# A hybrid decoder layer on eight cores: weight blocks fetched in pairs, rows of 16 KB, 2 MB a transfer

## The chip, the cores and the metric

One Trainium2 chip, all 8 of its NeuronCores. Every core runs the same program on its own share of the tokens and reads its own copy of all weights from HBM. The metric is the device time of the slowest core, in microseconds (us); lower is better. Before the change it is 973.08 us, the median of three runs.

## What is computed

One layer with two halves, all in float32. With `x` of 512 tokens by 2048, and `c` a vector of 2048:

```python
mod = jax.nn.silu(c) @ w_ada[layer] + b_ada[layer]          # six vectors of 2048
sh1, sc1, g1, sh2, sc2, g2 = split(mod, 6)
u = x * (1.0 + sc1) + sh1
y = token_mixer(u, positions, w_in, w_gla_gate, ..., w_out) # gated linear attention | dilated attention
x = layer_norm(ALPHA * x + (1.0 + g1) * y, ln1_g, ln1_b)
u = x * (1.0 + sc2) + sh2
y = conv_ffn(u, w_up, conv_w, conv_b, w_down)               # 2048 -> 2 x 5632 -> 2048
x = layer_norm(ALPHA * x + (1.0 + g2) * y, ln2_g, ln2_b)
```

The weights are what is large: `w_ada` 2048 x 12288, `w_in`, `w_out`, `w_up` 2048 x 11264 and `w_down` 5632 x 2048, over 300 MB together. Each core has 64 tokens of its own (and two before them), so each weight is read once per core and used on few columns.

## The kernel before

**Blocks.** The weights come as 293 blocks of 1 MB: 128 partitions, 2048 floats (8 KB) each. There are two kinds. 96 "ada" blocks hold one 128-row tile each of the transposed `w_ada`; VectorE (DVE) multiplies a block by `silu(c)` and sums along the row, in one instruction (L859), and is then done with it. 197 "w" blocks hold two halves of 1024 columns of the matmul weights; the first eight of them (`w_first`) are 1824 floats wide and not 2048. For each half, ScalarE (ACT) writes a rounded copy `wH` (L594) and DVE the remainder `wL = raw - wH` (L851), and TensorE (PE) then does three matmuls with each tile (L1156). When DVE has written the second half's `wL`, the block's buffer is free. So it is always DVE that frees a buffer, in the order of its own program.

**The order.** `make_plan` writes one list of steps, `PLAN`; every engine walks through it and does the steps that are its own. `RING_BLOCKS` is the order in which blocks are first used in it, and the order in which they are fetched. Blocks are called by their number in it here, 0 to 292. Up to 160 belong to the projections, to attention and to the output projection; from 161 (`FFN_BLOCK`) on all are "w" blocks of the feed-forward part.

**The ring.** The blocks go through 5 buffers, block n into buffer n mod 5. From block 161 on three more buffers (`more`) join, that lie over tiles which are free once the first half is over: their first fetch waits for the semaphore `y_step` to reach 8, which DVE's last step of the output projection (`y`, L1060 and L1063) sets. SyncE (SP) issues all fetches from one queue, in order:

```python
if BEFORE[n] is not None:                                  # the block that had this buffer
    sp.wait_ge(*freed(RING_BLOCKS[BEFORE[n]]))
elif SLOTS[n] >= RING:
    sp.wait_ge(S["y_step"], 8)
...
sp.dma_start(ring[SLOTS[n]][:, 0:size], source).then_inc(landed[SLOTS[n]], 16)
```

Since SP takes its waits in order, a fetch that waits holds back all behind it. The consumers wait for their own block's landing (`block_ready`). In HBM the rows of 2048 floats lie 2240 apart (`PITCH`), rows of `w_first` without a space. The last block is fetched in two halves. Beside the ring, SP fetches 16 tiles of `x_t` (256 KB, rows of 2 KB that lie 32 KB apart), and ACT's queue 4 of `x_nat` (1 MB, rows of 8 KB that lie 32 KB apart) and constants.

Of the kernel before, what the change touches and what calls it, by code (L numbers as in the profile page):

```python
# [23 lines left out]
F32 = mybir.dt.float32  # L24
# [5 lines left out]
P = 128  # L30
D = 2048
T = 512
KT = D // P
# [271 lines left out]
RING_BLOCKS = [b for b in BLOCKS if b[0] != "x"]  # L305
BLOCK_AT = {b: n for n, b in enumerate(RING_BLOCKS)}
FFN_BLOCK = BLOCK_AT["w", FIRST_HALF["ua", 0] // 2]


def ring_slots():  # L310

    late = [(FFN_BLOCK + i) % RING for i in range(RING)] + list(range(RING, RING + MORE))
    slots, before, count, last, seen = [], [], [], {}, {}
    for n in range(len(RING_BLOCKS)):
        s = n % RING if n < FFN_BLOCK else late[(n - FFN_BLOCK) % (RING + MORE)]
        slots.append(s)
        before.append(last.get(s))
        seen[s] = seen.get(s, 0) + 1
        count.append(seen[s])
        last[s] = n  # L320
    return slots, before, count


SLOTS, BEFORE, SLOT_COUNT = ring_slots()


def split_slots():
# [13 lines left out]
ADA_RANK = {i: r for r, i in enumerate(ADA_ORDER)}  # L341


def build(nc, x_t, x_nat, c_in, pos_rows, w_first, w_stream, w_ada_t, w_gate, vec, tok_rows, span_win,
          win_mask, band_bias, eye, folds, ln_sel, ln_rows, gnorm_rows, out):
# [12 lines left out]
    wL = [sb(f"wL{s}", [P, HALF], F32R) for s in range(W_RING)]  # L358
    csil = sb("csil", [P, D], F32)
# [10 lines left out]
    gstat = sb("gstat", [Q, 2, GH], F32)  # L370
    astat = sb("astat", [Q, AH, 3], F32)
    lstat = sb("lstat", [P, 2, 8], F32)
    base = used[0]

    def over(name, shape, dt, kb):

        return sb(name, shape, dt, at=base + int(kb * 1024) // 32 * 32)
# [89 lines left out]
    landed = [nc.alloc_semaphore(f"ring{s}_in") for s in range(RING + MORE)]  # L467
    wH += [over(f"wHmore{s}", [P, HALF], F32R, kb) for s, kb in enumerate((128, 24, 56, 64))]
    wL += [over(f"wLmore{s}", [P, HALF], F32R, kb + 4) for s, kb in enumerate((128, 24, 56, 64))]
    ring += [over(f"more{s}", [P, SLOT], F32, 8 * s) for s in range(MORE)]  # L470

    def bank(b, rows=P, cols=T):
        return ps[0:rows, b, 0:cols]

    def block_source(item):
        what, i = item
        if what == "ada":
            return w_ada_t[i][:, 0:SLOT], SLOT
        if i < KT // 2:
            return w_first[i], 2 * FIRST_W  # L480
        return w_stream[i - KT // 2][:, 0:SLOT], SLOT
# [10 lines left out]

    def block_ready(item):
        n = BLOCK_AT[item]
        return landed[SLOTS[n]], 16 * SLOT_COUNT[n]

    def raw_half(h):

        slot = ring[SLOTS[BLOCK_AT["w", h // 2]]]
# [24 lines left out]
    with nc.Block() as block:  # L524

        @block.sync
        def _(sp):

            sp.dma_start(c_row[0:1, :], c_in).then_inc(S["c_in"], 16)
            sp.dma_start(vecs[:], vec).then_inc(S["const_in"], 16)  # L530
            for item in BLOCKS:
                if item[0] == "x":
                    k = item[1]
                    if k >= X_RING:
                        sp.wait_ge(S["uf_ready"], k - X_RING + 1)
# [7 lines left out]
                source, size = block_source(item)  # L543
                if n < len(RING_BLOCKS) - 1:
                    sp.dma_start(ring[SLOTS[n]][:, 0:size], source).then_inc(landed[SLOTS[n]], 16)
                else:

                    sp.dma_start(ring[SLOTS[n]][:, 0:HALF], source[:, 0:HALF]).then_inc(landed[SLOTS[n]], 16)
                    sp.dma_start(ring[SLOTS[n]][:, HALF:SLOT], source[:, HALF:SLOT]).then_inc(S["last_in"], 16)
# [276 lines left out]
        def _(dve):  # L826
            V = nc.vector
# [18 lines left out]
            for step, i in PLAN:  # L846
                if step == "prep":
                    raw, size = raw_half(i)
# [3 lines left out]
                        .then_inc(S["w_lo"], 1)  # L852
                elif step == "ada":

                    slot = ring[SLOTS[BLOCK_AT["ada", i]]]
# [3 lines left out]
                    V.tensor_tensor_reduce(out=slot[:], in0=slot[:], in1=csil[:], scale=1.0, scalar=0.0,  # L859
                                           op0=ALU.mult, op1=ALU.add, accum_out=mod[:, i:i + 1])\  # L860
                        .then_inc(S["ada_dot"], 1)
                    if i == GATE1 + KT - 1:
# [25 lines left out]
                elif step == "u":  # L888
# [10 lines left out]
                    if k >= 2:  # L899
                        dve.wait_ge(S["ul_ready"], k - 1)  # L900
                    V.scalar_tensor_tensor(out=tmp4[:, k % 2, :], in0=xs, scalar=mod[:, SCALE1 + k:SCALE1 + k + 1],  # L901
                                           in1=xs, op0=ALU.mult, op1=ALU.add).then_inc(S["uf_ready"], 1)
                elif step == "ulow":
# [3 lines left out]
                                           scalar=mod[:, SHIFT1 + k:SHIFT1 + k + 1],  # L907
                                           in1=uH[:, k, :].bitcast(F32), op0=ALU.add, op1=ALU.subtract)\
# [27 lines left out]
                elif step == "la":  # L936
# [3 lines left out]
                                           in0=ps[:, 0:4, :].rearrange("p b t -> p (b t)"), scalar=0.0,  # L940
                                           in1=tmp4[:].rearrange("p b t -> p (b t)"), op0=ALU.min, op1=ALU.subtract)\
# [26 lines left out]
                elif step == "gkey":  # L968
                    h = i
# [12 lines left out]
                elif step == "gmask":  # L982

                    h = i
# [38 lines left out]
                elif step == "z":  # L1023

                    if i < KT:
# [3 lines left out]
                                               in1=zt[:, i % 3, :], op0=ALU.mult, op1=ALU.add)\  # L1029
# [574 lines left out]
```

## Time and profile before

| what | us |
|---|---|
| median of 3 runs | 973.08 |
| the runs | 973.08, 970.29, 973.67 |
| the profiled execution: span of its slowest core, core 4 | 971.9 |
| spans of its eight cores | 963.6 to 971.9 |

| engine, core 4 | busy us | share of the span |
|---|---|---|
| PE, matmuls | 851.3 | 88% |
| DVE | 847.5 | 87% |
| ACT | 578.5 | 60% |
| DMA, packets of SP's queue | | 94.4% of 16 engines' time |

The profile gives spans of the profiled execution and not its own time with the launch; the span of 971.9 lies 1.2 us under the median and inside the three runs. Busy shares are means over stages that differ: a stretch is read by the views that split time (the slices of the page, the table of windows). In the chain of work that ended last, 45% of the span is DMA, 29% DVE, 16% PE. A DMA's share in a stretch is the part of the time in which the 16 DMA engines had a packet in hand, on the mean; a packet in hand may be waiting for HBM.

### The profile page before, as it was taken

The numbers are of one execution on the slowest core, as the hardware profiler recorded it, in microseconds if no ns is written. First come the engines' busy times: TensorE is split into PE (matmuls) and PEld (weight loads), VectorE is DVE, ScalarE is ACT, GpSimd is POOL, SyncE is SP. The second block draws the span as 40 slices with busy tenths as digits, with TensorE's granted clock in tenths as the row PEclk, the third lists the DMA queues.
The fourth block names the chain that finished last, engine by engine and source line by source line (L and its number), as shares of the span: only waits on it lengthen the run. The fifth ranks groups of instructions, "written<-read, shape, count | busy, mean of one in ns | idle before, by whom it ended". The sixth has DMA issues, their size and how long they took to land.

```text
span 971.9 us, 10749 instructions; the slowest of 8 cores (963.6 to 971.9 us)
## 1 busy us (share of the span) xinstructions
PE 851.3 (88%) x3834; PEld 563.1 (58%) x3834; DVE 847.5 (87%) x1086; ACT 578.5 (60%) x828; POOL 11.4 (1%) x7
## 2 busy tenths in 40 slices
PE   2767879999798889989999789998987999989986
PEld 1545656787455457878875456555544555545553
DVE  6888888778989999988989889988989988879887
ACT  1311212544454555647776599877876877978773
POOL 0000000000000000000000000000004000000000
PEclk9988777788799999999999989999999999999999
DMA  9999999996999999999999999999999999999993
GB/s 278 328 327 334 339 335 340 339 334 214 325 346 342 329 328 335 329 347 342 335 336 341 343 332 342 343 337 337 339 342 335 342 339 346 343 332 343 344 335 107
DMA packets 46778, 317.89 MB, mean 327 GB/s; under 512 B 5283, under 2 KB 5605, under 8 KB 9856
## 3 DMA queue, kind: packets, MB, share of 16 engines
q1 hardware_dynamic: 45074, 311.32, 94.4%
q10 hardware_dynamic: 1651, 5.89, 2.0%
q8 instruction: 31, 0.51, 0.2%
q14 instruction: 22, 0.18, 0.1%
HBM read 316.40 MB, written 0.52 MB: 326 GB/s over the span
## 4 chain that ended last, share of the span: by engine, by line
DMA 45%; DVE 29%; PE 16%; ACT 5%; issue 4%; SPq 0%; DVEq 0%; ACTq 0%
DMA ring<-w_stream 25%; PE ps L1156 16%; DVE wL L851 12%; DMA ring<-w_ada_t 11%; DMA more<-w_stream 9%; DVE ring L859 7%; DVE wLmore L851 4%; ACT wH L594 3%; ACT u2f L796 1%; DVE wsum L1001 0%; DVE kA L954 0%; DVE uL L906 0%; DVE zL L1035 0%; DVE tmp L950 0%; DVE yc L1133 0%
## 5 line engine op out<-in xcount | busy, mean ns | idle before, releaser
L851 DVE TENSOR_TENSOR wL<-ring,wH 128x1024 fp32r<-128x1024 f32 (+1 forms) x230 | 269.2, 1212 | 68.9 <-ACT wH L594 68.0
L594 ACT ACTIVATE wH<-ring 128x1024 fp32r<-128x1024 f32 (+1 forms) x230 | 231.0, 1045 | 130.1 <-DMA ring<-w_stream 101.0
L859 DVE CUSTOM_DVE_ANT_0 ring<-ring,csil 128x2048 f32<-128x2048 f32 x96 | 218.2, 2286 | 13.4 <-DMA ring<-w_ada_t 12.3
L1156 PE MATMUL ps<-uH,wH 128*128 128x512 f32 x208 | 94.9, 456 | 45.3 <-DVE uL L906 24.6
L1156 PE MATMUL ps<-uH,wL 128*128 128x512 f32 x208 | 93.0, 447 | 0.0
L1156 PE MATMUL ps<-uL,wH 128*128 128x512 f32 x208 | 92.7, 446 | 0.0
L851 DVE TENSOR_TENSOR wLmore<-ring,wHmore 128x1024 fp32r<-128x1024 f32 x68 | 85.2, 1301 | 6.9 <-ACT wHmore L594 6.4
L1156 PEld LDWEIGHTS ps<-uH,wH 128*128 128x128 f32 x208 | 45.3, 218 | 64.8 <-issue 31.3
L851 DVE TENSOR_TENSOR wLmore<-more,wHmore 128x1024 fp32r<-128x1024 f32 x64 | 75.1, 1220 | 6.0 <-ACT wHmore L594 5.9
L597 ACT ACTIVATE uH<-tmp,mod 128x512 fp32r<-128x512 f32 x16 | 11.6, 723 | 114.3 <-DVE tmp L901 114.3
L1156 PE MATMUL ps<-wHmore,u2H 128*66 128x512 f32 x176 | 72.1, 409 | 6.1 <-DVE wLmore L851 6.1
L594 ACT ACTIVATE wHmore<-ring 128x1024 fp32r<-128x1024 f32 x68 | 68.7, 1058 | 11.8 <-DMA ring<-w_stream 9.9
L594 ACT ACTIVATE wHmore<-more 128x1024 fp32r<-128x1024 f32 x64 | 64.2, 1053 | 12.5 <-DMA more<-w_stream 11.6
L1156 PE MATMUL ps<-wHmore,u2L 128*66 128x512 f32 x176 | 71.5, 406 | 0.0
L1156 PE MATMUL ps<-wLmore,u2H 128*66 128x512 f32 x176 | 71.4, 406 | 0.0
L1156 PE MATMUL ps<-wH,u2H 128*66 128x512 f32 x176 | 70.0, 398 | 1.5 <-DVE wL L851 1.5
L1156 PE MATMUL ps<-wH,u2L 128*66 128x512 f32 x176 | 70.3, 399 | 0.0
L1156 PE MATMUL ps<-wL,u2H 128*66 128x512 f32 x176 | 69.8, 397 | 0.0
L1156 PE MATMUL ps<-PT,xn 128*128 128x264 f32 x256 | 61.9, 390 | 1.6 <-ACT zt L708 1.6
L1156 PEld LDWEIGHTS ps<-PT,xn 128*128 128x128 f32 x256 | 47.6, 192 | 10.3 <-ACT zt L708 1.8
L1156 PEld LDWEIGHTS ps<-uL,wH 128*128 128x128 f32 x208 | 45.0, 217 | 12.3 <-issue 1.3
L1156 PEld LDWEIGHTS ps<-uH,wL 128*128 128x128 f32 x208 | 45.4, 218 | 11.5 <-issue 1.3
(218 smaller groups left out, 1489.4 us busy)
## 6 DMA issues: line engine op xcount, KB each, us to landing
ring<-w_stream SPq DMA_DIRECT2D x140, 1024.0 KB, 15.4
ring<-w_ada_t SPq DMA_DIRECT2D x96, 1024.0 KB, 12.2
more<-w_stream SPq DMA_DIRECT2D x48, 1024.0 KB, 20.9
ring<-w_first SPq DMA_DIRECT2D x8, 912.0 KB, 13.8
xk<-x_t SPq DMA_DIRECT2D x16, 256.0 KB, 13.7
xn<-x_nat ACTq DMA_DIRECT2D x4, 1024.0 KB, 11.2
ring<-w_stream SPq DMA_DIRECT2D x2, 512.0 KB, 19.5
out<-outf SPq DMA_DIRECT2D x2, 256.0 KB, 2.1
```

The source lines that it names most:

```text
L594: A_(split_half(i)[0][:, 0:size], raw, ACT.Copy).then_inc(S["w_hi"], 1)
L597: A_(uH[:, i, :], tmp4[:, i % 2, :], ACT.Identity, bias=mod[:, SHIFT1 + i:SHIFT1 + i + 1])\
L796: A_(u2f[:, k, :], ps[:, UT_BANK[c % 2], f * Q:(f + 1) * Q], ACT.Identity, scale=lnA[:, 0, k:k + 1], bias=lnA[:, 1, k:k + 1]).then_inc(S[" ...
L851: V.tensor_tensor(lo[:, 0:size], raw, hi[:, 0:size].bitcast(F32), ALU.subtract)\
L859: V.tensor_tensor_reduce(out=slot[:], in0=slot[:], in1=csil[:], scale=1.0, scalar=0.0, op0=ALU.mult, op1=ALU.add, accum_out=mod[:, i:i + 1])\
L1156: return nc.tensor.matmul(out_, lhsT, rhs, start=first, stop=last, skip_group_check=True)
```

## The change

Blocks that follow one another in the fetch order are put side by side in HBM, as one row of 16 KB per partition, and fetched by one transfer of 2 MB. The five buffers become three places of 2, 2 and 1 blocks, so that five blocks still come in three fetches; from block 161 on there are four places of 2 (the place of one grows over the overlaid tiles, `more4`, and a fourth, `more6`, lies wholly on them; both wait for `y_step` 8 first). A fetch waits until all earlier blocks of its place are free, and both blocks of a pair are ready when the whole pair has landed. The first group and the last are exceptions: their two blocks are fetched one by one (`alone`), the last block in halves as before. Rows of the new array `w_groups` lie 16 KB apart, with no space between; a place in it that holds a block of 1824 floats is still 2048 wide, and where such a block comes first in a pair the transfer takes the full row.

```diff
-PITCH = SLOT + 192
-RING = 5
+PAIR_SLOTS = 4
+ROOM = 5
...
-def ring_slots():
...
+def make_groups():
+    groups, n = [], 0
+    while n < len(RING_BLOCKS):
+        if n < FFN_BLOCK:
+            place = len(groups) % 3
+            size = min((2, 2, 1)[place], FFN_BLOCK - n)
+        else:
+            if n == FFN_BLOCK:
+                late = [(len(groups) + i) % 3 for i in range(3)] + [3]
+                start = len(groups)
+            place, size = late[(len(groups) - start) % 4], 2
+        alone = n == 0 or n + size == len(RING_BLOCKS)
+        groups.append((place, list(range(n, n + size)), alone))
+        n += size
+    return groups
...
+def lane(n):
+    g, cell = PLACE[n]
+    place, members, alone = GROUPS[g]
+    return cell if alone else 2 * place
...
-    ring = [sb(f"ring{s}", [P, SLOT], F32) for s in range(RING)]
+    ring = [sb(f"ring{s}", [P, (1 if s == ROOM - 1 else 2) * SLOT], F32, at=ring_at + 4 * s * SLOT)
+            for s in range(0, ROOM, 2)]
+    ring += [sb(f"more{s}", [P, 2 * SLOT], F32, at=ring_at + 4 * s * SLOT) for s in (4, 6)]
...
     def block_ready(item):
         n = BLOCK_AT[item]
-        return landed[SLOTS[n]], 16 * SLOT_COUNT[n]
+        return landed[lane(n)], 16 * LANDINGS[n]
...
-                if BEFORE[n] is not None:
-                    sp.wait_ge(*freed(RING_BLOCKS[BEFORE[n]]))
-                elif SLOTS[n] >= RING:
-                    sp.wait_ge(S["y_step"], 8)
...
+                g = PLACE[n][0]
+                place, members, alone = GROUPS[g]
+                if n == members[0]:
+                    for kind in ("ada", "w"):
+                        old = [RING_BLOCKS[m] for m in range(n) if RING_BLOCKS[m][0] == kind and PLACE[m][1] // 2 == place]
+                        if old:
+                            sp.wait_ge(*freed(old[-1]))
+                    if n >= FFN_BLOCK and place >= 2:
+                        sp.wait_ge(S["y_step"], 8)
+                    if not alone:
+                        size = (len(members) - 1) * SLOT + block_size(RING_BLOCKS[members[-1]])
+                        to = ring[place + (n >= FFN_BLOCK and place >= 2)]
+                        sp.dma_start(to[:, 0:size], w_groups[g][:, 0:size]).then_inc(landed[lane(n)], 16)
...
-    w_stream = spaced(w_stream.reshape(-1, P, SLOT))
-    w_ada_t = spaced(w_ada[0].T.reshape(6 * KT, P, D))
+    w_stream = w_stream.reshape(-1, P, SLOT)
+    w_ada_t = w_ada[0].T.reshape(6 * KT, P, D)
+    w_groups = np.zeros((len(GROUPS), P, 2 * SLOT), f32)
...
```

What SP issues changes at two places that the prediction speaks of. The first is in the projections, on SP, blocks 60 to 66 before: each row is a fetch of one block into one of the buffers `ring0` to `ring4`, and waits for `w_lo` (a "w" block's second `wL`) or `ada_dot` (an "ada" block's sum) of the block that had that buffer.

```order
L545 DMA ring0_49<-w_stream 128x2048 [waits w_lo]
L545 DMA ring1_50<-w_ada_t 128x2048 [waits ada_dot]
L545 DMA ring2_51<-w_ada_t 128x2048 [waits ada_dot]
L545 DMA ring3_52<-w_ada_t 128x2048 [waits w_lo]
L545 DMA ring4_53<-w_stream 128x2048 [waits ada_dot]
L545 DMA ring0_49<-w_ada_t 128x2048 [waits w_lo]
L545 DMA ring1_50<-w_stream 128x2048 [waits ada_dot]
```

The same blocks after the change: the pairs 60 and 61, 62 and 63, the single block 64, and the pair 65 and 66.

```order
L587 DMA ring0_71<-w_groups 128x4096 [waits w_lo,ada_dot]
L587 DMA ring2_72<-w_groups 128x4096 [waits w_lo,ada_dot]
L587 DMA ring4_73<-w_groups 128x2048 [waits w_lo,ada_dot]
L587 DMA ring0_71<-w_groups 128x4096 [waits w_lo,ada_dot]
```

Block 65 waited for block 60 alone (the sixth row before); now it waits for 60 and 61.

The second is on SP where the feed-forward part begins. Before, blocks 160 to 169: six more blocks go into the ring, 160 to 165, ahead of the first that waits for `y_step`.

```order
L545 DMA ring0_49<-w_stream 128x2048 [waits w_lo]
L545 DMA ring1_50<-w_stream 128x2048 [waits w_lo]
L545 DMA ring2_51<-w_stream 128x2048 [waits w_lo]
L545 DMA ring3_52<-w_stream 128x2048 [waits w_lo]
L545 DMA ring4_53<-w_stream 128x2048 [waits w_lo]
L545 DMA ring0_49<-w_stream 128x2048 [waits w_lo]
L545 DMA more0_160<-w_stream 128x2048 [waits y_step]
L545 DMA more1_161<-w_stream 128x2048 [waits y_step]
L545 DMA more2_162<-w_stream 128x2048 [waits y_step]
L545 DMA ring1_50<-w_stream 128x2048 [waits w_lo]
```

After: block 159 alone, block 160 alone, the pair 161 and 162, and then the pair 163 and 164, which waits for `y_step`.

```order
L587 DMA ring4_73<-w_groups 128x2048 [waits w_lo,ada_dot]
L587 DMA ring0_71<-w_groups 128x2048 [waits w_lo,ada_dot]
L587 DMA ring2_72<-w_groups 128x4096 [waits w_lo,ada_dot]
L587 DMA more4_74<-w_groups 128x4096 [waits y_step,w_lo,ada_dot]
L587 DMA ring0_71<-w_groups 128x4096 [waits w_lo,ada_dot]
L587 DMA more6_75<-w_groups 128x4096 [waits y_step]
```

Of the blocks after 160, five were fetched ahead of that wait, and now two are. DVE's own order there is the same in both programs; after the change it reads as follows, where `ring0` is block 160, `ring2` block 161, and the step `y` whose second row sets `y_step` to 8 stands behind both halves of block 161.

```order
L899 TENSOR_TENSOR wL0_53<-ring0_71,wH0_49 128x1024 [waits w_hi]
L899 TENSOR_TENSOR wL1_54<-ring0_71,wH1_50 128x1024 [waits w_hi]
L899 TENSOR_TENSOR wL2_55<-ring2_72,wH2_51 128x1024 [waits w_hi]
L899 TENSOR_TENSOR wL3_56<-ring2_72,wH3_52 128x1024 [waits w_hi]
L1108 TENSOR_TENSOR res_127<-ps,g1row_126 66x512 [waits grow_ready,w_used]
L1111 SCALAR_TENSOR_TENSOR res_127<-xn_99,res_127 66x512 [waits y_step]
```

Nothing moved on DVE; what moved is when block 161 is there, since it now lands with block 162.

## Rows read from the trace of the kernel before

**Rows 1.** The page: its span, its DMA packets, SP's queue, and three groups of issues

```profile
span 971.9 us, 10749 instructions; the slowest of 8 cores (963.6 to 971.9 us)
...
DMA packets 46778, 317.89 MB, mean 327 GB/s; under 512 B 5283, under 2 KB 5605, under 8 KB 9856
...
q1 hardware_dynamic: 45074, 311.32, 94.4%
...
ring<-w_first SPq DMA_DIRECT2D x8, 912.0 KB, 13.8
xk<-x_t SPq DMA_DIRECT2D x16, 256.0 KB, 13.7
...
out<-outf SPq DMA_DIRECT2D x2, 256.0 KB, 2.1
```

**Rows 2.** Table of windows: busy us and (instructions) by engine, clock, DMA share, GB/s

```profile
core 4: us, PE busy (x) PEld busy (x) DVE busy (x) ACT busy (x) POOL busy (x), PEclk, DMA share, GB/s
...
25.00:150.00 125.00, 96.72 (x340) 71.23 (x341) 105.05 (x132) 24.83 (x32) 0.00 (x0) 0.84 0.99 333
...
222.00:235.00 13.00, 13.00 (x52) 10.79 (x51) 10.00 (x13) 5.13 (x7) 0.00 (x0) 0.81 0.34 112
...
250.00:550.00 300.00, 274.45 (x1590) 199.00 (x1589) 275.58 (x353) 175.71 (x286) 0.00 (x0) 0.98 0.99 337
550.00:575.00 25.00, 17.05 (x72) 10.05 (x71) 18.87 (x28) 18.30 (x34) 0.00 (x0) 0.80 1.00 335
575.00:735.00 160.00, 151.77 (x641) 87.19 (x639) 142.86 (x195) 130.00 (x175) 3.77 (x1) 0.98 1.00 340
735.00:950.00 215.00, 196.69 (x816) 115.26 (x816) 190.86 (x250) 171.14 (x237) 7.40 (x3) 0.97 1.00 339
950.00:972.00 22.00, 13.69 (x47) 7.45 (x46) 16.79 (x23) 7.33 (x9) 0.00 (x0) 0.89 0.22 84
```

**Rows 3.** Chain of waits: the piece of it before the dry stretch (start, us, what)

```profile
165.70 57.91 PE ps L1156 x200
```

**Rows 4.** Timeline of SP, 217 to 239 us (start, us, what, count)

```profile
217.58 0.33 SPq L545 DMA_DIRECT2D ring<-w_stream  x1
226.04 0.33 SPq L545 DMA_DIRECT2D ring<-w_ada_t  x1
232.31 4.96 SPq L545 DMA_DIRECT2D ring<-w_stream  x3
```

**Rows 5.** Timelines of ACT, DVE and SP, 548 to 554 us

```profile
548.85 2.01 ACT L594 ACTIVATE wH<-ring 128x1024 fp32r<-128x1024 f32 x2 [1.12 <-DMA ring<-w_stream]
...
549.95 2.36 DVE L851 TENSOR_TENSOR wL<-ring,wH 128x1024 fp32r<-128x1024 f32 x2 [0.62 <-ACT wH L594]
552.23 0.68 DVE L1060 TENSOR_TENSOR res<-ps,g1row 66x512 f32<-66x512 f32 x1
552.94 0.69 DVE L1063 SCALAR_TENSOR_TENSOR res<-xn,res 66x512 f32<-66x512 f32 x1
...
553.65 1.62 SPq L545 DMA_DIRECT2D more<-w_stream  x3
```

**Rows 6.** Issues of single fetches on SP and their times to landing, first and last

```profile
L545 SPq DMA_DIRECT2D ring<-w_stream x1: 328/328/328, 322.8 to 322.8; - x1
DMA to landing us min/median/max: 5.8/5.8/5.8
...
L545 SPq DMA_DIRECT2D ring<-w_ada_t x1: 327/327/327, 463.1 to 463.1; - x1
DMA to landing us min/median/max: 6.9/6.9/6.9
```

**Rows 7.** Groups by line and form: how long DVE has one half, one ada block (busy, mean ns)

```profile
L851 DVE TENSOR_TENSOR wL<-ring,wH 128x1024 fp32r<-128x1024 f32 x214 | 252.3, 1220 | 57.4 <-ACT wH L594 56.5
L859 DVE CUSTOM_DVE_ANT_0 ring<-ring,csil 128x2048 f32<-128x2048 f32 x96 | 218.2, 2286 | 13.4 <-DMA ring<-w_ada_t 12.3 <-ACT csil L585 0.5
```

**Rows 8.** DMA queues, 300 to 400 us: packets, MB, share (q1 SP's, q10 ACT's)

```profile
q1 hardware_dynamic: 4268, 31.10, 92.0%
q10 hardware_dynamic: 294, 2.11, 6.6%
```

More of the change, by code:

```diff
@@ L307, with landings @@
 FFN_BLOCK = BLOCK_AT["w", FIRST_HALF["ua", 0] // 2]
-def ring_slots():
[L312 to L324, printed above, removed]
+def make_groups():
[13 more added lines that the diff above has]
+    return groups
+GROUPS = make_groups()
+PLACE = {}
+for g, (place, members, alone) in enumerate(GROUPS):
+    for at, n in enumerate(members):
+        PLACE[n] = (g, 2 * place + at)
+def lane(n):
+    g, cell = PLACE[n]
+    place, members, alone = GROUPS[g]
+    return cell if alone else 2 * place
+def landings():
+    seen, count = {}, {}
+    for g, (place, members, alone) in enumerate(GROUPS):
+        for s in sorted({lane(n) for n in members}):
+            seen[s] = seen.get(s, 0) + 1
+            for n in members:
+                if lane(n) == s:
+                    count[n] = seen[s]
+    return count
+LANDINGS = landings()
 def split_slots():
@@ L341, with build @@
 ADA_RANK = {i: r for r, i in enumerate(ADA_ORDER)}
-def build(nc, x_t, x_nat, c_in, pos_rows, w_first, w_stream, w_ada_t, w_gate, vec, tok_rows, span_win,
+def build(nc, x_t, x_nat, c_in, pos_rows, w_groups, w_gate, vec, tok_rows, span_win,
           win_mask, band_bias, eye, folds, ln_sel, ln_rows, gnorm_rows, out):
@@ L466, in build, with block_size @@
     x_in = [nc.alloc_semaphore(f"x{s}_in") for s in range(X_RING)]
-    landed = [nc.alloc_semaphore(f"ring{s}_in") for s in range(RING + MORE)]
+    landed = [nc.alloc_semaphore(f"ring{s}_in") for s in range(2 * PAIR_SLOTS)]
     wH += [over(f"wHmore{s}", [P, HALF], F32R, kb) for s, kb in enumerate((128, 24, 56, 64))]
     wL += [over(f"wLmore{s}", [P, HALF], F32R, kb + 4) for s, kb in enumerate((128, 24, 56, 64))]
-    ring += [over(f"more{s}", [P, SLOT], F32, 8 * s) for s in range(MORE)]
     def bank(b, rows=P, cols=T):
         return ps[0:rows, b, 0:cols]
[L475 to L481, printed above, removed]
+    def block_size(item):
+        return 2 * FIRST_W if item[0] == "w" and item[1] < KT // 2 else SLOT
     def freed(item):
@@ L494, in block_ready, with cell @@
         n = BLOCK_AT[item]
-        return landed[SLOTS[n]], 16 * SLOT_COUNT[n]
+        return landed[lane(n)], 16 * LANDINGS[n]
+    def cell(item):
+        n = BLOCK_AT[item]
+        g, at = PLACE[n]
+        at -= 2 * GROUPS[g][0]
+        place = GROUPS[g][0] + (n >= FFN_BLOCK and GROUPS[g][0] >= 2)
+        return ring[place][:, at * SLOT:(at + 1) * SLOT]
     def raw_half(h):
-        slot = ring[SLOTS[BLOCK_AT["w", h // 2]]]
+        slot = cell(("w", h // 2))
         size = FIRST_W if HALVES[h][0] == "first" else HALF
@@ L538, in _ @@
                 n = BLOCK_AT[item]
-                if BEFORE[n] is not None:
-                    sp.wait_ge(*freed(RING_BLOCKS[BEFORE[n]]))
-                elif SLOTS[n] >= RING:
-                    sp.wait_ge(S["y_step"], 8)
[L543 to L549, printed above, removed]
+                g = PLACE[n][0]
[11 more added lines that the diff above has]
+                        sp.dma_start(to[:, 0:size], w_groups[g][:, 0:size]).then_inc(landed[lane(n)], 16)
+                if alone:
+                    at = members.index(n) * SLOT
+                    to = cell(item)
+                    if n < len(RING_BLOCKS) - 1:
+                        sp.dma_start(to, w_groups[g][:, at:at + SLOT]).then_inc(landed[lane(n)], 16)
+                    else:
+                        sp.dma_start(to[:, 0:HALF], w_groups[g][:, at:at + HALF]).then_inc(landed[lane(n)], 16)
+                        sp.dma_start(to[:, HALF:SLOT], w_groups[g][:, at + HALF:at + SLOT])\
+                            .then_inc(S["last_in"], 16)
             for c in range(2):
@@ L853, in _ @@
                 elif step == "ada":
-                    slot = ring[SLOTS[BLOCK_AT["ada", i]]]
+                    slot = cell(("ada", i))
                     if ADA_RANK[i] == 0:
@@ L1494 @@
     x, w_ada, w_in, w_out, w_up, w_down = (np.asarray(a) for a in (x, w_ada, w_in, w_out, w_up, w_down))
-    def spaced(blocks):
-        out = np.zeros(blocks.shape[:2] + (PITCH,), f32)
-        out[:, :, 0:SLOT] = blocks
-        return out
     def tiles(w):
@@ L1541 @@
         at += n // 2
-    w_stream = spaced(w_stream.reshape(-1, P, SLOT))
-    w_ada_t = spaced(w_ada[0].T.reshape(6 * KT, P, D))
+    w_stream = w_stream.reshape(-1, P, SLOT)
+    w_ada_t = w_ada[0].T.reshape(6 * KT, P, D)
+    w_groups = np.zeros((len(GROUPS), P, 2 * SLOT), f32)
+    for g, (place, members, alone) in enumerate(GROUPS):
+        for at, n in enumerate(members):
+            what, i = RING_BLOCKS[n]
+            block = w_ada_t[i] if what == "ada" else w_first[i] if i < KT // 2 else w_stream[i - KT // 2]
+            w_groups[g, :, at * SLOT:at * SLOT + block.shape[1]] = block
     w_gate = np.concatenate([np.asarray(w_gla_gate)[0], np.asarray(b_gla_gate)[0][None]])
@@ L1591 @@
             "vec": own_vec, **own_constants, **shared})
-    order = ("x_t x_nat c_in pos_rows w_first w_stream w_ada_t w_gate vec tok_rows span_win win_mask "
+    order = ("x_t x_nat c_in pos_rows w_groups w_gate vec tok_rows span_win win_mask "
              "band_bias eye folds ln_sel ln_rows gnorm_rows").split()
```

7 lines of the change are left out of this document (4 added, 3 removed).

## The prediction

> **What bounds the kernel now.** I read the page first: SP's queue has a packet in hand for 94.4% of the time of the 16 DMA engines, and the core moves 317.89 MB in a span of 971.9 us [rows 1]. No compute engine comes near that (PE 88%, DVE 87%). Then the table of windows, to see whether that holds in each stage [rows 2]. The reader is to see the column DMA share: 0.99 or 1.00 from 25 to 150 us and from 250 to 950 us, at 333 to 340 GB/s, whatever PE and DVE do beside it. It is not so in two places only: from 222 to 235 us the share is 0.34, so 0.66 x 13 = 8.6 us are dry, and from 950 us on it is 0.22, the tail after the last landing, 0.78 x 22 = 17 us. (The start costs some 2 us and is the same in both kernels.) So time is an account: bytes over rate, and dry time, and tail. With 8 KB rows alone, 575 to 735 us, the rate is 340 GB/s: a 1 MB block takes 3.1 us. Since the share is 1.00 all through the feed-forward part, DMA time that is lost anywhere before is not made good there; each us dry is a us at the end.
>
> Why is it dry at 222? The chain of waits shows PE at work without a stop from 165.7 us for 57.9 us [rows 3]; DVE waits for PE there and frees no buffers, so SP issues at 217.58, then at 226.04 and 232.31 [rows 4].
>
> **The change, part by part.** What an issue itself costs SP (0.33 us, rows 4) lies beside transfers, so about 130 issues fewer are worth nothing. What is left are five terms.
>
> *More bytes.* Seven of the eight `w_first` blocks come first in a pair, and the row takes their 224 unused floats along: 7 x 128 x 224 x 4 B = 0.80 MB, at 340 GB/s **2.4 us**. They lie in the stretch at share 0.99 [rows 2], with no cover.
>
> *The dry stretch.* Block 65 now waits for block 61 as well, and cannot be issued at 226.04 but at 232.31, with block 66 [rows 4]. Before, 4.4 us of transfers (0.34 x 13) went through in this window: the rest of block 64, and block 65. When DMA starts again, 65 is still to be fetched. That is one block, **3.1 us**; at the least nothing (if 64, one fetch later in the queue now, fills the same time), at the most 6.3, the whole delay.
>
> *Entry to the feed-forward part.* The pair 163 and 164 waits for `y_step` 8. That wait was there before, but with five blocks ahead of it in the queue beyond block 160, 15.5 us of transfers; now there are two. And the wait cannot end before block 161 is there: on DVE the step `y` stands behind both halves of block 161. In the trace ACT starts on block 161 at 548.85, as it lands; DVE has its halves done at 552.31, `y` runs until 553.63, and SP issues at 553.65 [rows 5]: 4.8 us from landing to issue. Now 161 lands with 162, and when they have landed nothing is in the queue. So DMA is dry for these 4.8 us and for the time from issue to the first bytes. For that I take the stores of 256 KB at the end, 2.1 us to landing [rows 1], less 0.8 us for their bytes: 1.3 us. Together **6.1 us**; 4.8 at the least, and 8 if the chain behind 161 is slower with four halves arriving at once. The trace has share 1.00 here [rows 2].
>
> *Less slack.* While a pair is in use, three blocks can be on their way and not four, 3.1 us less cover; and a fetch is issued one use later, 2.29 us for an ada block, two halves of 1.22 for a w block [rows 7]. Where fetches land 12 us or more after their issue this is covered by what is queued ahead. It is not where the queue is thin: between 250 and 550 us there are six single fetches that land within 7 us, the first at 322.8 (5.8 us), the last at 463.1 (6.9) [rows 6]. Of these 5.8 and 6.9 us, 1.3 are the start and 3.1 the block itself, so 1.4 to 2.5 us of other transfers were ahead. A fetch later by 2.3 to 2.4 us runs dry by up to 1.0; as an issue after a dry spot begins thin again, and first members wait for second ones, I take 1.2 us for each, **7 us**; nothing at the least, 15 at the most. From 575 us on there are eight buffers either way, and no term.
>
> *Tail.* The pair before the last lands as one, so ACT starts on four halves 3.1 us later and has them in hand when the last two blocks come; some of that remains: **1.5 us** (0 to 3).
>
> The sum is 2.4 + 3.1 + 6.1 + 7 + 1.5 = 20 us; its ends are 7 and 35.
>
> *The rate of the new rows.* No row of the trace is 16 KB, so I bound it. From above: in 25 to 150 us the rate is 333 against 340, and the 2 KB rows of `x_t` (3.9 MB of its 41.6 MB) may be why. If all else ran at 340 they took 14.1 us, 277 GB/s: 118 ns for a row of 2 KB on one engine, against 386 for 8 KB. A straight line through both gives 743 ns for 16 KB, 353 GB/s, +3.8%: 318.7 MB in 903 us and not in 937, **34 us less**. From below: `x_nat`, 8 KB rows that lie a power of two apart, as the new rows do and the old did not, took 6.6% of the engines' time for 2.11 MB, SP's rows beside them 92.0% for 31.10 MB [rows 8]: 5.7% more for a byte. On 937 us that is **53 us more**. I take no change, 340 GB/s: the nearest row is the one of 8 KB, its packets at share 1.00 leave no gaps between transfers for a larger transfer to close, and both ends rest on rows that differ in more than the size.
>
> On that spacing the Trainium skill says (DMA: Bandwidth & Descriptors, "Latency and other measured facts") that copies ran at 207 GB/s at a row pitch of 512 KiB, at 164 at 2 MiB and at 103 at 4 MiB, and that laying tiles out contiguously cures it. By it 16 KB rows without a space lose nothing, and the sum stays as it is; the 5.7% of `x_nat` differs from that, and a measurement decides, so the case stays with a smaller chance than it would have.
>
> So 971.9 + 20 = 992 us for the span; the median of the runs lies 1.2 us above it: **993 us**.
>
> **The rivals.**
>
> *Larger rows pay (faster).* The place is each of the engines' packets: if a row has a fixed price, as the line through 2 KB and 8 KB says, 993 - 34 = **959 us**. It decides the sign from 348 GB/s on (20 us of 937, +2.2%). For it: the 333 against 340. Against it: `x_t` rows also lie a power of two apart, so their price may be the spacing, which the change does not take away. The Trainium skill gives about 358 GB/s as a core's share when both cores of a pair read (HBM Reference, "Specifications"); an estimate from that page alone, all bytes at 358, would be 47 us less, 946 us. The trace's 340 agrees with it as far as it goes, being under it.
>
> *A little of it.* A rate up by 1 to 2.2% gives 973 to 984 us.
>
> *The spacing costs.* As `x_nat`: 993 + 53 = **1046 us**. For it: rows 8. Against it: those rows shared the engines with a second queue.
>
> *The slack was never needed.* Only the two terms that the order forces remain, 2.4 and 4.8: **980 us**. Against it: the thin spots of rows 6.
>
> That the rows are cut into packets of 8 KB, so that the change is one of order alone, would leave the forecast as it is.
>
> **How the numbers follow.** Forecast (983 to 1005): 0.45. Larger rows pay: 0.14. A little of it: 0.15, half of it within 0.5%. The spacing costs, in whole or in part: 0.14. Slack not needed: 0.12, a third of it within 0.5%. Half a per cent, 968 to 978 us, is about what a measurement of this kernel can tell from no change. So faster 0.14, same 0.12, slower 0.74. The range goes from 966, which takes in some of the first rival, to 1032, part of the third.
>
> **What would show it.** Packets: some 28,000 and not 46,778 if rows go whole (128 pairs save 128 rows each, and 16 small packets of the count of landings). The share of DMA should fall to near 0 for 6 us shortly before SP's first `more` issue, with DVE's `y` as what ended SP's wait; the dry stretch near 225 should be longer by about 3 us; small dry spots should stand between 300 and 500 us; and the rate at share 1.00 in the feed-forward part should be 340. A rate of 348 or more there, or a share that stays at 1.00 through 550 us, would prove the forecast wrong.

## The result and the profile after

The changed kernel takes 1017.08 us (median of 4 runs, 1016.06 to 1017.24); the kernel before ran beside it at 972.02 (970.29 to 973.67). The ratio is 1.0453, 95% interval 1.0432 to 1.0474: slower by 45 us. The forecast was 993, slower by 20. In some executions the cores of one die show a lower granted clock and the time is some per cent longer, whatever the kernel: the ratios here leave these out, the medians and ranges do not.

The page of the changed kernel: its span, its packets, SP's queue (packets, MB, share), and the issues of pairs (count, KB each, us to landing).

```profile
span 1015.3 us, 10769 instructions; the slowest of 8 cores (1002.1 to 1015.3 us)
...
DMA packets 28346, 318.68 MB, mean 314 GB/s; under 512 B 3235, under 2 KB 3557, under 8 KB 6912
...
q1 hardware_dynamic: 26642, 312.11, 89.6%
...
ring<-w_groups SPq DMA_DIRECT2D x96, 2048.0 KB, 11.8
```

Beside [rows 1]: packets fell from 46778 to 28346, as rows of 16 KB that go whole would have it, and 0.79 MB more is fetched. The queue's share of the engines' time fell from 94.4% to 89.6%. The span is 43.4 us longer (1015.3 - 971.9).

The table of windows of the changed kernel (columns as in [rows 2]):

```profile
core 6: us, PE busy (x) PEld busy (x) DVE busy (x) ACT busy (x) POOL busy (x), PEclk, DMA share, GB/s
25.00:150.00 125.00, 93.90 (x327) 69.34 (x328) 103.53 (x132) 25.62 (x32) 0.00 (x0) 0.83 0.99 329
210.00:214.00 4.00, 4.00 (x17) 3.34 (x16) 4.00 (x5) 3.25 (x5) 0.00 (x0) 0.81 0.74 221
222.00:238.00 16.00, 16.00 (x62) 13.13 (x61) 13.11 (x15) 6.14 (x9) 0.00 (x0) 0.81 0.58 208
250.00:550.00 300.00, 252.87 (x1468) 186.29 (x1466) 247.30 (x324) 155.50 (x265) 0.00 (x0) 0.95 0.89 306
250.00:575.00 325.00, 274.64 (x1559) 198.54 (x1558) 269.85 (x346) 171.69 (x281) 0.00 (x0) 0.96 0.89 307
575.00:592.00 17.00, 10.71 (x50) 6.19 (x49) 14.13 (x20) 6.54 (x7) 0.00 (x0) 0.93 0.41 149
592.00:775.00 183.00, 167.06 (x688) 95.14 (x687) 151.38 (x204) 141.68 (x201) 0.00 (x0) 0.94 1.00 339
775.00:990.00 215.00, 194.28 (x816) 113.82 (x815) 190.07 (x255) 168.47 (x237) 11.12 (x3) 0.98 1.00 342
990.00:1015.30 25.30, 17.34 (x61) 9.49 (x59) 20.07 (x28) 10.39 (x13) 0.00 (x0) 0.95 0.18 73
```

The reader compares the last column, GB/s, stretch by stretch with [rows 2], and turns bytes that did not move into time at 340 GB/s:

| stretch, us | before, GB/s | after, GB/s | not moved, MB | us |
|---|---|---|---|---|
| 25 to 150 | 333 | 329 | 0.5 | 1.5 |
| 250 to 575 | 337 (335 in the last 25) | 307 | 9.7 | 28.5 |
| 575 to 592 | 340 | 149 | 3.2 | 9.6 |
| the 0.79 MB more | | | 0.79 | 2.3 |

At the end both move the same 1.85 MB (84 GB/s x 22 us, 73 x 25.3), after needs 3.3 us more for it. The dry stretch near 225 did not grow: 8.6 us before (0.66 x 13), now 6.7 (0.42 x 16) and 1.0 at 210 us (0.26 x 4); from 150 to 250 us as a whole both kernels move 307 GB/s, so it adds nothing. The feed-forward part moves 339 and 342 GB/s, as before. Together 28.5 + 9.6 + 2.3 + 1.5 + 3.3 = 45.2 us, for the 43.4 of the span. So most of the loss, 38 us, is DMA time lost between 250 and 592 us, and two thirds of the 43.4 fall in the 325 us in which [rows 2] show a share of 0.99 or 1.00.

What such a lost spot looks like: the longest one before 575 us. Group 78 of the fetches, a pair (blocks 130 and 131), holds a w block and an ada block. First ACT, then DVE, then SP (start, us, what, [idle before, and what ended it]):

```profile
475.59 2.00 ACT L642 ACTIVATE wH<-ring 128x1024 fp32r<-128x1024 f32 x2 [3.46 <-DMA ring<-w_groups]
```

```profile
476.68 2.36 DVE L899 TENSOR_TENSOR wL<-ring,wH 128x1024 fp32r<-128x1024 f32 x2 [2.30 <-ACT wH L642]
478.96 0.77 DVE L1083 TENSOR_TENSOR zL<-zt,zH 128x264 fp32r<-128x264 f32 x2
479.64 0.17 DVE L1088 RECIPROCAL gstat<-gstat 66x4 f32<-66x4 f32 x1
479.85 1.67 DVE L1093 SCALAR_TENSOR_TENSOR catG<-catG,gstat,gnorm 66x256 f32<-66x256 f32 x4
481.55 1.22 DVE L1097 TENSOR_TENSOR catG<-catG,sg 66x1024 f32<-66x1024 f32 x1
482.69 0.42 DVE L1083 TENSOR_TENSOR zL<-zt,zH 128x264 fp32r<-128x264 f32 x1
483.04 2.28 DVE L907 CUSTOM_DVE_ANT_0 ring<-ring,csil 128x2048 f32<-128x2048 f32 x1
```

```profile
485.36 0.33 SPq L587 DMA_DIRECT2D ring<-w_groups  x1
```

The pair has landed at 475.59. DVE has taken the w block by 479.04 (476.68 + 2.36), and in the kernel before SP would refill its buffer then. But DVE's program has 4.0 us of attention work next (L1083 to L1097, and L1083 once more), so it takes the ada block only from 483.04 to 485.32, and SP issues the refill at 485.36: 6.3 us after the w block was done with. The windows of the same spot:

```profile
479.00:480.00 1.00, 1.00 (x7) 0.84 (x6) 0.96 (x5) 0.14 (x1) 0.00 (x0) 1.00 0.99 418
480.00:481.00 1.00, 1.00 (x6) 0.87 (x5) 1.00 (x3) 0.81 (x2) 0.00 (x0) 1.00 0.64 270
481.00:482.00 1.00, 1.00 (x9) 0.82 (x8) 0.96 (x3) 0.10 (x2) 0.00 (x0) 1.00 0.24 98
482.00:483.00 1.00, 1.00 (x20) 1.00 (x19) 1.00 (x2) 1.00 (x3) 0.00 (x0) 1.00 0.10 16
483.00:485.00 2.00, 2.00 (x15) 1.77 (x13) 2.00 (x2) 2.00 (x4) 0.00 (x0) 1.00 0.00 0
485.00:487.00 2.00, 2.00 (x12) 1.66 (x12) 2.00 (x3) 1.69 (x6) 0.00 (x0) 1.00 0.00 0
487.00:488.00 1.00, 1.00 (x20) 1.00 (x19) 1.00 (x4) 0.02 (x1) 0.00 (x0) 1.00 0.66 131
```

The share falls in steps, 0.64, 0.24, 0.10, then is zero: all that was issued has landed (the last of it is block 134, a single one). The first bytes of the fetch issued at 485.36 move in the window from 487. PE is busy all through: nothing downstream was waiting here, and yet the time is gone for good, because the DMA engines are what bounds the kernel: from 592 us on their share is 1.00.

The other long spot is the entry to the feed-forward part. ACT, DVE and SP of the changed kernel, beside [rows 5]:

```profile
584.25 2.00 ACT L642 ACTIVATE wH<-ring 128x1024 fp32r<-128x1024 f32 x2 [3.85 <-DMA ring<-w_groups]
```

```profile
585.34 2.36 DVE L899 TENSOR_TENSOR wL<-ring,wH 128x1024 fp32r<-128x1024 f32 x2 [2.30 <-ACT wH L642]
587.62 0.68 DVE L1108 TENSOR_TENSOR res<-ps,g1row 66x512 f32<-66x512 f32 x1
588.33 0.69 DVE L1111 SCALAR_TENSOR_TENSOR res<-xn,res 66x512 f32<-66x512 f32 x1
```

```profile
589.42 0.33 SPq L587 DMA_DIRECT2D more<-w_groups  x1
```

Pair 161 and 162 lands at 584.25, DVE's `y` ends at 589.02 and SP issues the first `more` pair at 589.42, the chain that the prediction drew, 5.2 us where it had 4.8. The share of the whole 17 us is 0.41.

### The profile page after: what moved, and what is told of

Read it like the earlier page. It is cut to its first block, busy times and chain, and to the rows that moved or that the text cites. A ratio compares the mean times of both kernels' runs of the same rounds, so it can differ in the third digit from the quotient of the medians.

```text
span 1015.3 us, 10769 instructions; the slowest of 8 cores (1002.1 to 1015.3 us)
## 1 busy us (share of the span) xinstructions
PE 858.1 (85%) x3834; PEld 565.9 (56%) x3834; DVE 845.5 (83%) x1086; ACT 573.5 (56%) x828; POOL 11.3 (1%) x7
## 2 busy tenths in 40 slices
DMA packets 28346, 318.68 MB, mean 314 GB/s; under 512 B 3235, under 2 KB 3557, under 8 KB 6912
## 3 DMA queue, kind: packets, MB, share of 16 engines
q1 hardware_dynamic: 26642, 312.11, 89.6%
## 4 chain that ended last, share of the span: by engine, by line
DMA 53%; DVE 28%; PE 11%; ACT 4%; issue 3%; SPq 0%; DVEq 0%; ACTq 0%
DMA ring<-w_groups 48%; DVE wL L899 14%; PE ps L1204 11%; DVE ring L907 6%; DMA more<-w_groups 4%; ACT wH L642 4%; DVE wLmore L899 2%; DMA vecs<-vec 1%; DVE wsum L1049 0%; DVE zL L1083 0%; DVE kA L1002 0%; DVE tmp L998 0%; DVE tmp L1000 0%; DVE prod L1195 0%; DVE mk L1043 0%
## 5 line engine op out<-in xcount | busy, mean ns | idle before, releaser
L899 DVE TENSOR_TENSOR wL<-ring,wH 128x1024 fp32r<-128x1024 f32 (+1 forms) x262 | 304.1, 1212 | 91.2 <-ACT wH L642 90.8
L642 ACT ACTIVATE wH<-ring 128x1024 fp32r<-128x1024 f32 (+1 forms) x262 | 259.0, 1044 | 178.6 <-DMA ring<-w_groups 156.7
L899 DVE TENSOR_TENSOR wLmore<-more,wHmore 128x1024 fp32r<-128x1024 f32 x132 | 159.0, 1258 | 19.9 <-ACT wHmore L642 19.5
L642 ACT ACTIVATE wHmore<-more 128x1024 fp32r<-128x1024 f32 x132 | 130.0, 1047 | 38.4 <-DMA more<-w_groups 38.3
L1204 PE MATMUL ps<-PT,xn 128*128 128x264 f32 x256 | 65.1, 404 | 8.2 <-ACT zt L756 8.2
L1204 PE MATMUL ps<-wH,zH 128*66 128x128 f32 (+1 forms) x192 | 46.7, 268 | 13.1 <-DVE wL L899 12.1
L1204 PE MATMUL ps<-wH,uwH 128*66 128x512 f32 x80 | 36.3, 453 | 13.4 <-DVE wL L899 13.4
## 6 DMA issues: line engine op xcount, KB each, us to landing
ring<-w_groups SPq DMA_DIRECT2D x34, 1024.0 KB, 11.2
```

What stands on the lines that cost most here:

```text
L642: A_(split_half(i)[0][:, 0:size], raw, ACT.Copy).then_inc(S["w_hi"], 1)
L899: V.tensor_tensor(lo[:, 0:size], raw, hi[:, 0:size].bitcast(F32), ALU.subtract)\
L1204: return nc.tensor.matmul(out_, lhsT, rhs, start=first, stop=last, skip_group_check=True)
```

## The experiments

Each was timed beside the kernel before on the chip that it ran on: e1 to e4, e5 to e9 and f1 to f4 on a chip each, where the kernel before took 975.4, 971.5 and 979.3 us. So it is the ratios that are compared. "Share" is the DMA share in the windows 250 to 550 and 550 to 600 us of each one's profile (before: 0.99 and 1.00; after: 0.89 and 0.74).

| run | what it is | us | ratio to before, 95% interval | share |
|---|---|---|---|---|
| e1 | before, no space between rows | 977.04 | 1.0018 [0.9991, 1.0046] | 0.99, 0.99 |
| e2 | after, space between rows | 1010.35 | 1.0360 [1.0322, 1.0398] | 0.91, 0.75 |
| e3 | joint refill alone | 992.64 | 1.0192 [1.0148, 1.0235] | 0.96, 0.85 |
| e7 | joint landing alone | 983.59 | 1.0113 [1.0070, 1.0156] | 0.97, 0.97 |
| e9 | both, in transfers of 1 MB | 1010.85 | 1.0410 [1.0351, 1.0468] | 0.91, 0.79 |
| e4 | before, one buffer fewer | 988.75 | 1.0152 [1.0081, 1.0223] | 0.92, 0.99 |
| e5 | pairs from block 161 on | 979.73 | 1.0083 [1.0054, 1.0113] | 0.99, 0.92 |
| e6 | pairs up to block 160 | 1003.72 | 1.0340 [1.0268, 1.0412] | 0.89, 0.97 |
| f4 | before, 3 places for split halves | 1003.03 | 1.0230 [1.0124, 1.0335] | 0.95, 0.93 |
| f1 | f4 with a sixth buffer | 999.61 | 1.0203 [1.0106, 1.0301] | 0.97, 0.88 |
| f3 | after, 3 places for split halves | 1033.58 | 1.0570 [1.0503, 1.0636] | 0.87, 0.78 |
| f2 | f3 with room for three full pairs | 1013.38 | 1.0395 [1.0284, 1.0505] | 0.90, 0.84 |

**The spacing of rows (e1, e2).** In the kernel before, and in the kernel after:

```diff
-PITCH = SLOT + 192
+PITCH = SLOT
```

> The kernel before with its 8 KB rows side by side, without the 192 floats between them; nothing else. If the spacing costs (theory: rows that lie a power of two apart are read more slowly, in the flow or when a dry DMA starts again), this is slower than before by 1 to 4%, 982 to 1010 us. If only the pairing costs, it is 972 us within 4.

```diff
-    w_groups = np.zeros((len(GROUPS), P, 2 * SLOT), f32)
+    w_groups = np.zeros((len(GROUPS), P, 2 * SLOT + 192), f32)
```

> The changed kernel with 192 floats between its rows of 16 KB. If the spacing costs, most of the 45 us come back and this is under 995 us. If the pairing costs through its waits and landings, it is 1017 us within 5.

Single rows lose nothing by lying side by side: the interval of e1 holds 1 and the share is 0.99. Pairs with a space are still slower than before by 3.6%, at 1010.35 us where 1012 was the least that pairing alone was expected to give. They stand some 9 us under after (1.0453 - 1.0360). The windows place these: from 250 to 550 us the profiled core of e2 moves 316 GB/s at a share of 0.91, that of after 306 at 0.89, while from 600 to 950 us, at share 1.00, they move 342 and 341. So it is less dry time and no faster flow; why there is less stays open, and e9 below, without a space, stands as low.

**The two waits apart (e3, e7).** A pair couples its blocks twice: both must be free before either is fetched again, and both must have landed before either is read. e3 is the kernel after with each block fetched and landing by itself, in rows of 8 KB, so that only the joint refill is left (all eight `w_first` blocks go in full width here, 0.92 MB more than before):

```diff
-        alone = n == 0 or n + size == len(RING_BLOCKS)
+        alone = True
```

> The changed kernel, each block fetched by a transfer of its own with a landing of its own, while a fetch still waits until both blocks of the place are free. All eight w_first blocks are fetched in full width, 0.9 MB and 2.7 us more than before. If the joint landing costs (a first block that has landed lies there until the second has), most of the 45 us come back: 975 to 988 us. If the joint wait costs (a free half of a place is not refilled), little comes back: 1005 to 1017 us. If both, about 995 us.

e7 is the kernel before, its refills one by one, with a reader of either block waiting for both:

```diff
     def block_ready(item):
         n = BLOCK_AT[item]
-        return landed[SLOTS[n]], 16 * SLOT_COUNT[n]
+        return landed[LANES[n]], 16 * LANDINGS[n]
```

(`LANES` gives the semaphore that both transfers of a pair raise, `LANDINGS` the count when both are in.)

> The kernel before, its fetches and refills one by one, but a reader of either block of a pair waits until both have landed: the joint landing alone. Theory that the joint landing and the joint refill each take part of the slack: 985 to 998 us, as much as the joint refill alone gave (992.6). Rival, that the joint landing costs only next to a joint refill (a pair alone in flight): 974 to 980. Rival, that the coarse transfer is the cost: no change, 972 to 977.

Each costs by itself: the joint refill 1.9% (some 19 us, of which 2.7 are the added bytes), about what was expected if both cost; the joint landing 1.1% (11 us), just under the 985 us that its theory asked for. The windows of e3, and of e7, from 250 to 550 and from 550 to 600 us:

```profile
250.00:550.00 300.00, 266.37 (x1538) 195.32 (x1537) 264.83 (x340) 166.47 (x277) 0.00 (x0) 0.96 0.96 324
550.00:600.00 50.00, 39.72 (x166) 23.39 (x165) 39.16 (x47) 32.79 (x49) 0.00 (x0) 0.85 0.85 284
```

```profile
250.00:550.00 300.00, 270.88 (x1558) 196.05 (x1557) 268.02 (x345) 171.34 (x281) 0.00 (x0) 0.97 0.97 330
550.00:600.00 50.00, 41.60 (x178) 24.28 (x177) 42.95 (x58) 38.48 (x58) 0.00 (x0) 0.90 0.97 329
```

At 0.96 and 0.97 each of them is dry for 9 to 12 of the 300 us. The entry (the second row of each) is lost by the joint refill, 0.85, far more than by the joint landing, 0.97.

**Both waits, but small transfers (e9).** The kernel after, each pair as two transfers of 1 MB in rows of 8 KB that raise one semaphore:

```diff
-                        sp.dma_start(to[:, 0:size], w_groups[g][:, 0:size]).then_inc(landed[lane(n)], 16)
+                        for at in range(0, size, SLOT):
+                            end = min(at + SLOT, size)
+                            sp.dma_start(to[:, at:end], w_groups[g][:, at:end]).then_inc(landed[lane(n)], 16)
```

> The kernel after, with each pair fetched as two transfers of 1 MB in rows of 8 KB that land on the same semaphore, so that both waits stay joint: a reader of either block waits for both, and both are issued when both places are free. What goes is the 2 MB transfer with its 16 KB packets alone. Theory: the cost is the two joint waits, and the size of transfer and packet is nothing, so 1010 to 1020 us, the DMA idle in the same spots as after. Rival: the coarse transfer itself costs (16 engines finish it further apart, and an idle queue restarts more slowly with 16 KB packets), so 995 to 1005.

```profile
250.00:550.00 300.00, 265.44 (x1498) 194.00 (x1497) 256.15 (x334) 161.55 (x271) 0.00 (x0) 0.93 0.91 316
550.00:600.00 50.00, 37.59 (x154) 21.39 (x152) 39.13 (x49) 31.98 (x48) 0.00 (x0) 0.86 0.79 268
```

1.0410 against 1.0453, with intervals that overlap: the two waits account for some 40 of the 45 us without any 2 MB transfer or 16 KB packet. (The rows of 8 KB lie 16 KB apart in e9 and e3; from 600 to 950 us, at share 1.00, they move 340 and 341 GB/s, so this costs nothing.) What is left for the coarse transfer is 4 us, and it may be nothing. Together the waits cost more than apart: 4.1% against 1.9% + 1.1%.

**One buffer fewer (e4).** The kernel before with four buffers up to block 160 (`n % 4` for `n % RING`), and no pair anywhere:

> The kernel before with four buffers up to block 160 and not five, single blocks, eight buffers after as before. If the slack of one more block in flight is what the pairs cost, this shows dry spots between 300 and 550 us like those of the changed kernel and is 985 to 1000 us. If four single blocks are enough, it is under 978 us, and what the pairs cost is their grain and not the number of blocks in flight.

```profile
250.00:550.00 300.00, 278.97 (x1511) 206.05 (x1510) 256.88 (x332) 163.09 (x272) 0.00 (x0) 0.88 0.92 314
550.00:600.00 50.00, 38.97 (x165) 22.10 (x164) 40.23 (x49) 34.84 (x51) 0.00 (x0) 0.93 0.99 331
```

The cover of one block of 3.1 us, taken away for good, costs 1.5% (0.8 to 2.2), 15 us. No wait is joint in it, so slack alone is worth that much here.

**Where (e5, e6).** Pairs only from block 161 on, single blocks before; and pairs only up to block 160, single blocks in eight buffers after. In both the table that `make_groups` returns is another one, and the code that reads it follows; as in e3, 0.92 MB more than before is fetched. (In e5 the first two pairs go to the places that are free first, so two pairs are ahead of the wait for `y_step` and not one as in after.) The lines of the table:

```diff
-            place = len(groups) % 3
-            size = min((2, 2, 1)[place], FFN_BLOCK - n)
+            first, size, alone = n % 5, 1, True
```

> Pairs only from block 161 on, the first of the feed-forward; before it single blocks in five places, and the first two pairs go to the places that the plan frees first. Theory: the feed-forward runs by bytes over the rate with four pairs of room, and pays its entry alone, so 976 to 985 us. Rival, that pairs cost all along: 990 to 1000.

```diff
-            place, size = late[(len(groups) - start) % 4], 2
+            first, size, alone = late[(n - FFN_BLOCK) % 8], 1, True
```

> Pairs only up to block 160, single blocks in eight places from 161 on. Theory: most of the loss lies in the 325 us from 250 to 575 where five places hold two and a half pairs, so 1000 to 1010 us, with no idle DMA at the entry to the feed-forward. Rival, that pairs cost all along: 990 to 995.

```profile
250.00:550.00 300.00, 276.69 (x1589) 201.32 (x1588) 275.33 (x351) 175.42 (x283) 0.00 (x0) 0.97 0.99 335
550.00:600.00 50.00, 38.08 (x167) 22.56 (x166) 38.65 (x52) 35.90 (x56) 0.00 (x0) 0.86 0.92 303
```

```profile
250.00:550.00 300.00, 258.86 (x1479) 190.64 (x1478) 249.82 (x328) 157.08 (x267) 0.00 (x0) 0.94 0.89 310
550.00:600.00 50.00, 38.35 (x163) 21.68 (x162) 40.85 (x50) 32.06 (x47) 0.00 (x0) 0.93 0.97 329
```

The first two rows are e5's: as before up to 550 us, and 4 us dry (0.08 x 50) at the entry; it costs 0.8%, 8 us. The last two are e6's: 33 us dry (0.11 x 300) ahead of the entry, as in after, and next to nothing at it; it costs 3.4%, 33 us. The two add up to 41 of the 45, but only roughly part by part: the added bytes, 2.7 us, are in both, and e5's entry is milder than after's, as it has one pair more ahead of the wait.

**Room given back (f1 to f4).** 8 KB a partition for a sixth block were to be had by keeping three places in place of four for the split halves (`W_RING`; in the feed-forward part seven in place of eight). The plan looks ahead by the same number: up to the feed-forward part only two halves, not four, are split before an even half is used, and 61 of the first 161 blocks are fetched in another order. So there are two controls with that alone, f4 of before and f3 of after, and one run of each with the sixth block (in f2 the third place holds a pair, three full pairs stand in the ring, and only the fourth place waits for `y_step`; in f1 `RING` goes from 5 to 6 and `MORE` from 3 to 2):

```diff
-W_RING = 4
+W_RING = 3
...
-ROOM = 5
+ROOM = 6
...
-            size = min((2, 2, 1)[place], FFN_BLOCK - n)
+            size = min((2, 2, 2)[place], FFN_BLOCK - n)
```

> The kernel before with three places in place of four for the split halves of ScalarE and VectorE up to the feed-forward, which frees 8 KB a partition: the control of the runs with six places for blocks. Theory: TensorE has work ahead of it while the stream bounds, so 972 to 980 us. Rival, that the split halves need their fourth place: 985 or more, and then the runs with it are read against each other alone.

> The same with the 8 KB given to a sixth place for single blocks. Theory: the kernel before stands dry for some 4 us between 250 and 550 us, so a sixth place gives back 0 to 5 us against the control. Rival, that slack is worth time beyond the dry spots: 8 us or more against the control.

> The kernel after with three places for the split halves: the control of its run with three full pairs of room. Theory: a block is freed when it is split, so fewer places for split halves free blocks later and cost after more than before: 1017 to 1035 us. Rival: no difference, 1012 to 1020.

> The kernel after with three places for the split halves, and the 8 KB given to the third place, which so holds a pair too: three pairs of room in place of two and a half up to the feed-forward. Theory that the dry spots between 250 and 575 us come of too little in flight: 15 to 30 us under its control, so 990 to 1005. Rival, that pairs cost by the joint waits whatever the room, or that the split halves' places are what holds up the frees: within 8 us of its control.

The sixth block gives the pairs 20 us back (1033.4 to 1034.3 us without, 1011.4 to 1023.1 with it) and single blocks nothing that these runs can tell (995.4 to 1013.4, 993.4 to 1002.3). That is what slack would do: pairs are short of it, singles are not. Both gains over the control were as expected, though f2 itself lies above its 990 to 1005 us, as its control is 16 us slower than after. The control f4 took 1003.03 us where 980 was the most expected. ACT's waits show what went along with it; first f4, then before (us in total, times, longest):

```profile
ACT wH L594 <- PE ps L1156: 74.1, 102, 3.5
```

```profile
ACT wH L594 <- PE ps L1156: 29.4, 30, 5.2
```

With a place fewer ACT waits for PE to release one 74.1 us in place of 29.4, and a block whose halves are not split is not freed. So splitting less far ahead costs the stream, too; how much of it is the place itself and how much the changed order, these runs do not separate. None of the twelve runs beats the kernel before.

## Why the prediction was right on the sign and wrong on the size

- *Bytes over rate.* Held: 0.79 MB more, 2.3 us (2.4 forecast), and no change of the rate. SP's queue from 700 to 900 us, before and then after (packets, MB, share):

```profile
q1 hardware_dynamic: 9291, 67.65, 99.1%
```

```profile
q1 hardware_dynamic: 4661, 67.93, 99.4%
```

  Half the packets at the same share carry the same bytes. 1040 and 528 of them are the small ones of the count of landings, 16 for each of 65 and 33 transfers; counted as nothing, they leave 0.994 x 200 us x 16 / 4133 = 770 ns for a packet of 16 KB, against 384 for one of 8 KB. Twice the bytes take twice the time: nothing of a row's price is fixed here. The rival that larger rows pay is out, and so is the one that the spacing costs (e1, and these rows themselves). The Trainium skill asks for 1 MiB or more a transfer for the most bandwidth (DMA: Bandwidth & Descriptors, "Rules for kernel authors"); these rows agree, and show no more to be had from 2 MB.
- *The dry stretch near 225.* Missed, small: 3.1 us forecast, none found. It was the low end of the bound, and came as the bound said: what is queued ahead, block 64 last, fills 222 to 228 us (share 0.98, before 0.15), and DMA is dry only after that (0.34 from 228 to 238 us).
- *Entry to the feed-forward part.* The mechanism was right to the wait on `y_step`; 9.6 us and not 6.1, past the upper end of 8. From landing to issue 5.2 us were right. What was left out is that the queue is thin before the landing already (the share is 0.55 and 0.12 in the two windows of 1 us from 575 us on, since the pair 161 and 162 is itself issued only at 576.55, when both blocks of its place are free), and that the first bytes come 2 us after the issue, not 1.3.
- *Less slack.* **This is the step that failed**: 7 us forecast, 15 at the most, and 28.5 us found between 250 and 575. It failed in two places. First, it counted six fetches, those that land within 7 us, and took the others as covered. The issues from 250 to 575 us of the kernel before (who waited for them; us to landing), and below it of the one after (count, KB each, median us to landing):

```profile
L545 SPq DMA_DIRECT2D ring<-w_stream x56: 327/328/461, 258.4 to 574.6; - x56
L545 SPq DMA_DIRECT2D ring<-w_ada_t x43: 327/328/328, 253.9 to 475.6; - x43
...
  ACT wH L594: 54.8, 29
...
DMA to landing us min/median/max: 5.8/11.2/17.8
```

```profile
ring<-w_groups SPq DMA_DIRECT2D x35, 2048.0 KB, 10.7
ring<-w_groups SPq DMA_DIRECT2D x19, 1024.0 KB, 11.0
```

  The median fetch before landed 11.2 us after its issue: less 1.3 for the start (the prediction's figure) and 3.1 for itself, 6.8 us of other transfers were ahead of it. Now a pair lands in 10.7 at the median, of which 1.3 and 6.2 are its own, and 3.2 us are ahead. The cover of every pair, not of six fetches, was more than halved; the single blocks keep theirs (11.0). e4 shows what one block less is worth without any pair: 15 us. Second, it priced the delay of the refill as one use, 2.29 or 2.4 us, the time DVE needs for the other block. The time that counts runs from the free of the first block to the free of the second, and it holds whatever stands between them in DVE's program. Of the 36 pairs that DVE frees between 250 and 575 us, 27 have 2.2 to 3.1 us between the two frees (the ends of DVE's last step on each block), much as the prediction had it. Nine have 3.8 to 6.7, more than the cover, since other work or a wait stands between; and at the refill of each of these nine the share falls:

  | refill issued, us | between the two frees, us | stretch, us | DMA share |
  |---|---|---|---|
  | 311.8 | 6.7 | 309.75 to 314.5 | 0.31 |
  | 325.9 | 4.7 | 325.25 to 328.5 | 0.43 |
  | 379.7 | 4.5 | 378.5 to 381.75 | 0.57 |
  | 387.2 | 4.5 | 386.25 to 389 | 0.28 |
  | 397.8 | 3.8 | 398 to 400.5 | 0.79 |
  | 421.5 | 4.4 | 420.25 to 424 | 0.52 |
  | 485.4 | 6.3 | 480 to 488.25 | 0.23 |
  | 513.6 | 6.5 | 509.75 to 516 | 0.26 |
  | 556.0 | 4.3 | 554.75 to 559.25 | 0.60 |

  These nine stretches hold some 24 of the 36 us (0.11 x 325) that the engines stand idle there. All nine delays are under the 6.8 us of cover that the median fetch had before; that they would not have run dry then is worked out and not run. (The trace of before also has a seventh fetch that lands within 7 us, issued at 253.9 us; it changes nothing.)
- *Joint landing.* The prediction had it in half a sentence ("first members wait for second ones"). e7 prices it: 11 us by itself.
- *Tail.* 1.5 forecast, 3.3 found, just past the end of 3; no run takes it apart.

The rival that slack was never needed fell with e4. Of what was to be seen, the packets, the wait ended by `y`, the dry spots and the rate came; the longer stretch near 225 did not.

## What to carry to other kernels

Where the stream itself is the bound, a coarser transfer is paid in slack, and slack is to be priced on every fetch, not on the few that land soonest: the time to landing, less the fetch's own transfer and start, is the cover that it has. A joint refill is late by all that the reader's program holds between its uses of the two blocks, so read that gap off the order of the reader, pair by pair, not off the price of one use: nine long gaps of 36 held two thirds of the dry time here. Transfers of 1 MB in rows of 8 KB at a share of 1.00 leave nothing for larger ones to win.

## What the runs showed of the hardware

- A transfer's end is ragged. In the spot at 480 us, where a block of 1 MB was the last thing in flight, the share went 0.64, 0.24, 0.10 in three windows of 1 us before it was zero. The Trainium skill says that the engines of a transfer finish independently and that the semaphore counts them (DMA: Bandwidth & Descriptors, "Why a DMA increments its semaphore by 16 and not by 1"); the trace agrees, and it means that the engines done first are idle before the landing, if nothing is queued behind.
- While some engines stand idle the others move a little faster: 307 GB/s at a share of 0.89 is 345 for a full one, against 340. It gives back little of what a dry spot takes. (The other cores have dry spots as well, shares of 0.89 to 0.92 from 250 to 575 us, so whose idle engines make the room is not told apart.)
- An issue into idle engines takes about 2 us to its first bytes: issued at 485.36 and 589.42, the share is zero until 487 and 591 us. Behind other transfers none of it shows (share 1.00 in the feed-forward part).
